# First attention: scores signalled bank by bank, and the first modulation group between the scores of its first two steps

### What is the reference?

```python
def adaln(cvec, w, b):
    m = (jax.nn.silu(cvec) @ w + b)[..., None, :]
    return jnp.split(m, 6, axis=-1)

def gqa_softmax(q, k, v, mask, sink):
    s = jnp.einsum('bkgqd,bkjd->bkgqj', q, k, ...) * (q.shape[-1] ** -0.5)
    if mask is not None:
        s = jnp.where(mask, s, NEG)
    ...
        sk = sink.astype(jnp.float32)[None, :, :, None, None]
        m = jnp.maximum(s.max(axis=-1, keepdims=True), sk)
        e = jnp.exp(s - m)
        p = e / (e.sum(axis=-1, keepdims=True) + jnp.exp(sk - m))
    return jnp.einsum('bkgqj,bkjd->bkgqd', p.astype(v.dtype), v)
```

### What does the change do?

In the scores, each of the four tiles of a step now carries its own signal: TensorE increments `att_s` after each tile, VectorE waits for one tile ahead of each reading, and TensorE waits for the one reading of the step before that frees the tile's bank. TensorE's order within a step becomes `b` outside, `s` inside, as VectorE reads. The products of modulation group 4 move from the end of step 1 to between the scores of steps 0 and 1, and with them the wait for the value copies (`v_ready`). ScalarE's program is unchanged.

```diff
@@ VectorE
                 def scores(c):
                     st = stats[:, 32 * (c % 2):32 * (c % 2) + 32]
-                    dve.wait_ge(att_s, c + 1)
-
                     if c >= 3:
                         dve.wait_ge(att_t, 4 * (c - 2))
...
                         for s in range(2):
+                            dve.wait_ge(att_s, 4 * c + 2 * b + s + 1)
                             dve.tensor_tensor_reduce(winL(c, b)[:, s, :], ps[:, 2 * b + s, :], table("band", s * TT, (s + 1) * TT), 1.0, -3e38,
                                                      ALU.add, ALU.max, st[:, 2 * b + s:2 * b + s + 1]).then_inc(att_l, 1)
@@ TensorE
                 def scores(c):
                     g = c // 2
-
-                    if c >= 1:
-                        pe.wait_ge(att_l, 4 * c)
-                    for s in range(2):
-                        for b in range(2):
-                            half = slice(64 * b, 64 * b + 64)
-                            mm = pe.matmul(ps[:, 2 * b + s, :], qall[half, c, s * P:(s + 1) * P], kd[half, g * TT:(g + 1) * TT],
-                                           start=True, stop=True)
-                    mm.then_inc(att_s, 1)
+                    for b in range(2):
+                        half = slice(64 * b, 64 * b + 64)
+                        for s in range(2):
+                            if c >= 1:
+                                pe.wait_ge(att_l, 4 * (c - 1) + 2 * b + s + 1)
+                            pe.matmul(ps[:, 2 * b + s, :], qall[half, c, s * P:(s + 1) * P], kd[half, g * TT:(g + 1) * TT],
+                                      start=True, stop=True).then_inc(att_s, 1)
...
                 scores(0)
+                pe.wait_ge(v_ready, 4)
+                ada(ATT_GROUPS[0])
                 for c in range(10):
...
                     if c == 1:
                         pe.wait_ge(qk_rope, 30)
-                        pe.wait_ge(v_ready, 4)
...
-                    if c - 1 in ATT_GROUPS:
+                    if c > 1 and c - 1 in ATT_GROUPS:
                         ada(ATT_GROUPS[c - 1])
```

### What does the profiler show before the change?

How to read it: one execution, slowest core, us unless ns; L and a number is a source line. 1 busy time by engine, 2 the same in 40 slices (tenths; PEclk the granted TensorE clock), 3 DMA queues, 4 the chain that set the end, 5 groups by cost and what they waited for, 6 DMA issues and landing times.

```text
span 1957.1 us, 29831 instructions
## 1 busy us (share of the span) xinstructions
PE 1832.1 (94%) x12110; PEld 1254.8 (64%) x12110; DVE 745.6 (38%) x1575; ACT 615.2 (31%) x1093; POOL 89.6 (5%) x108
## 2 busy tenths in 40 slices
PE   5988999989999997999999999999999999999997
PEld 4854899979899997967454444444444444444446
DVE  2575577546577744275321221221221221211216
ACT  3456455444455534365211111110110110110115
POOL 0000111010101101001000000000000000000001
PEclk8999999989999998989899999999999999999998
DMA  9638644445465553303999999999999999999991
GB/s 395 254 118 331 250 173 176 170 184 225 153 237 190 179 195 140 109 1 118 374 426 426 424 426 425 426 427 425 426 427 426 427 426 425 428 426 425 427 424 52
DMA packets 64942, 592.81 MB, mean 303 GB/s; under 512 B 6000, under 2 KB 9328, under 8 KB 10448
## 3 DMA queue, kind: packets, MB, share of 16 engines
q1 hardware_dynamic: 64416, 589.75, 73.8%
q10 hardware_dynamic: 432, 1.71, 0.2%
HBM read 590.39 MB, written 1.05 MB: 302 GB/s over the span
## 4 chain that ended last, share of the span: by engine, by line
PE 51%; DMA 28%; DVE 11%; ACT 7%; issue 3%; POOL 1%; SPq 1%; ACTq 0%; DVEq 0%; POOLq 0%
DMA ring<-in_experts 26%; PE ps L2351 15%; DVE wd_lo L1173 6%; ACT wd_hi L715 5%; PE ps L2361 3%; PE ps L1855 3%; PE ps L1851 3%; PE ps L1852 3%; PE ps L2338 2%; PE ps L1904 2%; PE ps L2120 2%; PE ps L2115 2%; PE ps L2116 2%; PE ps L1869 1%; PE ps L1870 1%
## 5 line engine op out<-in xcount | busy, mean ns | idle before, releaser
L2351 PE MATMUL ps<-ring,A 128*64 128x512 f32 x2112 | 468.5, 597 | 38.9 <-ACT A L1055 22.8
L2351 PEld LDWEIGHTS ps<-ring,A 128*64 128x64 f32 x2112 | 168.7, 137 | 333.8 <-issue 333.0
L1714 DVE TENSOR_TENSOR A<-ps,W 128x512 f32<-128x512 f32 x66 | 45.3, 687 | 788.9 <-PE ps L2388 788.9
L1173 DVE TENSOR_TENSOR wd_lo<-ring,wd_hi 128x2048 fp32r<-128x2048 f32 x107 | 245.4, 2297 | 188.0 <-ACT wd_hi L715 188.0
L1851 PE MATMUL ps<-aL_hi,wd_hi 128*128 128x256 f32 x1040 | 256.8, 285 | 3.7 <-ACT wd_hi L715 2.2
L1852 PE MATMUL ps<-aL_lo,wd_hi 128*128 128x256 f32 x1040 | 254.9, 283 | 0.0
L715 ACT ACTIVATE wd_hi<-ring 128x2048 fp32r<-128x2048 f32 x107 | 203.8, 1905 | 120.5 <-PE ps L2120 67.4
L2361 PE MATMUL ps<-ring,A 128*64 128x512 f32 x1056 | 233.9, 595 | 0.0
L1851 PEld LDWEIGHTS ps<-aL_hi,wd_hi 128*128 128x128 f32 x1040 | 199.3, 192 | 6.5 <-issue 5.2
L1852 PEld LDWEIGHTS ps<-aL_lo,wd_hi 128*128 128x128 f32 x1040 | 199.5, 192 | 0.1
L1044 ACT ACTIVATE A<-ps 128x512 f32<-128x512 f32 x66 | 39.4, 597 | 472.6 <-PE ps L2351 472.6
(11 more groups left out here) (362 smaller groups left out, 2219.6 us busy)
## 6 DMA issues: line engine op xcount, KB each, us to landing
ring<-in_experts SPq DMA_DIRECT2D x198, 2048.0 KB, 17.2
ring<-in_weights SPq DMA_DIRECT2D x161, 1024.0 KB, 5.2
hT<-in_x SPq DMA_DIRECT2D x1, 1024.0 KB, 7.7
hT<-in_ctx SPq DMA_DIRECT2D x1, 1024.0 KB, 15.0
hT<-in_weights SPq DMA_DIRECT2D x1, 1024.0 KB, 5.9
tab<-in_tables ACTq DMA_DIRECT2D x1, 768.0 KB, 10.1
out<-aT SPq DMA_DIRECT2D x2, 384.0 KB, 2.5
A<-in_tables SPq DMA_DIRECT2D x1, 548.0 KB, 5.8
```

What stands on the lines that cost most here:

```text
L1173: dve.tensor_tensor(wd_lo[:, b], cell(PLAN[name]["first"][k]["cell"]), wd_hi[:, b].bitcast(F32), ALU.subtract).then_inc(split_lo, 1)
L1714: dve.tensor_tensor(m_gl[:, j].rearrange("p c h n -> p (c h) n"), ps[:, 6 + j, :].rearrange("p (c n) -> p c n", c=8), b_up[:, bass.ds(e * ...
L2351: mm = pe.matmul(ps[h * CAP:(h + 1) * CAP, 4 + j, :], xg[:, c, :], w[:, c, h], start=(c == 0), stop=(c == KC - 1))
```

### What were the times without the change?

| what | value |
|---|---|
| time, median of 3 runs | 1959.42 us (1959.37 to 1959.73) |
| the profiled execution: its time, its span | 1958.98 us, 1957.1 us |
| busy over the span: TensorE, VectorE, ScalarE | 94%, 38%, 31% |
| attention, 109.6 to 194.7 us: TensorE busy, VectorE, ScalarE | 71.81, 50.11, 56.25 of 85.10 us |
| 194.7 to 420 us: TensorE busy, DMA share | 220.13 of 225.30 us, 0.53 |
| 420 to 930 us: TensorE busy, DMA share | 479.23 of 510.00 us, 0.42 |
| 930 to 1957 us: TensorE busy, DMA share | 972.78 of 1027.00 us, 0.96 |

### What was predicted before the run?

The attention was taken as bound by a chain between engines: 6 us at step 3's readings plus about 1.3 us at each of two later passes, together 8.5, less about 0.5 for new waits, giving 1951.4 us, range 1948.6 to 1954.8.

### Did it help?

New time over old: 0.9958, so close to no change.

The kernel takes 1951.19 us (median of 6 runs, 1949.28 to 1952.39) against 1959.39 us (6 runs): a ratio of 0.9958, 95% interval 0.9949 to 0.9968. The profiled execution took 1952.28 us with a span of 1950.5 us, 6.6 us shorter than the span before.

What follows compares the result with a forecast made beforehand.

Steps and rivals of the forecast that it cites:

- a chain from engine to engine: Attention: hand-offs between engines, not one engine, set its time; TensorE is busy 71.81 of its 85.10 us.
- what it gains reaches the end: Behind the attention: TensorE is busy 220.13 of 225.30 us, so nearly all of the gain should reach the end.
- its product fits into the first wait: First steps: group 4's 3.64 us go into TensorE's first wait, 3.28 us; second scores reached at about the old time.
- the slow clock that the prediction feared there: Group 4 before the second scores runs at slow clock, delaying readings: about 2 us slower, 1961.5 us; chance 0.03 slower.
- the readings of step 3 start 6 us sooner: VectorE's readings of step 3 start near 129 us instead of 134.94, 6 us sooner.
- 3.6 us of it for the group: Early attention: moving group 4 from after step 1 into the first wait contributes 3.6 us.
- 2.4 us for the sooner readings: First two steps: VectorE starts readings about 1 us sooner in each, bank by bank; about 2.4 us summed.
- the slow third scores go: Scores of step 2: the 3.14 us wait and slow 3.58 us scores (1.99 us elsewhere) mostly go.
- three of four tiles hide under the readings: Passes from readings to scores at 138.09 and 166.96 us: three of four tiles hidden, about 1.3 us each.
- the sum had 8.5: Whole attention: the sooner readings of step 3 and the two later passes together save 8.5 us.
- 0.5 us for new waits: Deduction from the attention's summed gain: about 0.5 us taken off for new waits.

### Why was the prediction right, and two of its steps were not?

The prediction said 1951.4 us, and 1951.19 us was measured. The main cause of the measured outcome is the handing over of score tiles bank by bank. With the signals alone, the modulation group in its old place, the attention took 80.46 us instead of 86.06, 5.60 us less; the moved group made it 79.50 us, 0.96 us less again. Together they took away all 8.5 us in which TensorE's scores waited for VectorE's readings, and saved about 1.6 us of slow clock; scores paced by the readings gave about 3.5 us back. Telling VectorE tile by tile is not enough: with TensorE still waiting for all four readings the attention took 84.41 us. TensorE waiting bank by bank without the rest was not run.

- That the attention is bound by a chain from engine to engine, and that what it gains reaches the end: right. Delaying the third scores by 1.75 us with extra products delayed the projection by 1.76 us, and behind the attention the profiled executions took 1761.43 us before and 1761.45 us after.
- That the group's weights are there and that its product fits into the first wait: right. It ran at 111.47 us in 3.64 us, as in its old place, so the slow clock that the prediction feared there did not come. The second scores began 5.49 us after the first, against 5.27 us before.
- That the readings of step 3 start 6 us sooner, 3.6 us of it for the group and 2.4 us for the sooner readings: the size was near, 5.23 us, and the split was wrong. The signals alone brought 4.29 us there and the group 0.94 us on top; moving the group alone brought 2.91 us. The two overlap: once the scores follow the readings, the group's product comes 4.25 us sooner in its old place, so there is little left for moving the group to win. In the wait it even stands in the way: the readings of step 1 start 6.65 us after the first scores, against 4.86 us with the signals alone. A term was priced by the length of the moved work, where the chain prices it by what else still holds that chain.
- That the slow third scores go: right. They stood at half of the granted clock before; in the whole change the clock is 1.00 throughout the attention. With short extra products that kept TensorE busy in the two waits, and nothing else changed, the readings of step 3 came 1.59 us sooner. That is what the clock was worth there in the old order; how much of the 4.29 us of the signals it makes, no run shows. It is not a gain by itself: in the profile of that same kernel the slow stretch came back at the fifth scores, and the attention was no shorter (86.12 us).
- That at the fifth and the eighth scores three of four tiles hide under the readings, 1.3 us each: mis-sized. They gave about 0.7 and 0.6 us. TensorE was busy with transposes until 131.59 and 160.04 us and could start no sooner; what it could win were its waits there before, 1.22 and 0.86 us, less what the pacing added to the scores (2.49 and 2.29 us against 1.99 us). The first of these waits could be read from the timeline before.

So the attention gave 6.6 us where the sum had 8.5 (its terms, 6 and twice 1.3, make 8.6), or 8 after 0.5 us for new waits. No new wait of TensorE for VectorE came; the cost was the pacing of the scores, about 3.5 us, for which the sum had nothing beyond that 0.5 us. The median moved by 8.2 us, and 6.6 us lies inside the interval of the ratio (0.9968 is 6.3 us); when both kernels were run again, their medians, 1958.47 and 1951.62 us, differed by 6.85 us. The same kernel varies outside the attention: in two profiles of it the first scores came at 109.55 and 110.53 us, and the stretch behind took 1761.45 and 1762.35 us. By that account the number was met partly by luck: the sum was high by 1.5 to 2 us, and the median fell on the same side. Where the shortest executions save their time was not traced.

The Trainium skill, "TensorE: Matmul & The Clock Gate", section "What's actually happening", says that the clock gate does not start anew with the kernel, so that one kernel can meet it differently from run to run, and that it knows two levels, 1.2 and 2.4 GHz. The traces agree: 0.50 and 1.00 are the granted clocks of single stretches inside the attention, and the two profiles of one kernel differ in the clock, 0.77 and 0.72 between 20 and 50 us, before any instruction that was changed. That this sets their starts is not shown.

### What carries over to other kernels?

Where one engine writes several banks and another reads them in order, signal and free them one by one before moving other work into the wait: the waits themselves go, and the moved work may then find nothing left to fill. Price a tile that overlaps a wait by the wait of the engine that would start sooner, not by the length of the work, and do not add two remedies for the same wait. Filler that holds the clock up is worth what the chain gains behind it, which the next wait may take back.

### What was not expected of the hardware?

The scores' tiles share the array in pairs. Four of them, two on each half of the 128 rows, take 1.99 us in either order of the two loops, but a single one takes about 0.85 us: the first was read 1.16 us and the second 2.01 us after the start, and six filling products on one half, all into one bank, took about 5.2 us (0.86 us each). The Trainium skill, "TensorEngine Tiling (Array Packing)", section "Key Properties", says that different tiles of the array can run in parallel; the trace agrees, with 1.99 us for four against 3.4 us for four times 0.85. It meant that signals by tile gave VectorE its first tile 0.85 us sooner than its second, and the second no sooner than before. And scores that follow the readings lose the pairing: in the whole change the third scores, each tile started behind its reading, take 3.95 us against 1.99 us, at a granted clock of 1.00 (timeline from 117.1 us):

```profile
116.96 3.95 PE L2037 MATMUL ps<-A 64*128 64x512 f32 x8
```
